# The expert gates of a product-key layer, placed by indirect adding transfers into device memory instead of by one-hot products

## The diff under test

The gate of every chosen expert goes to a matrix in device memory of 16,384 experts by 256 tokens. It is cleared beforehand with 64 transfers of 256 KB a layer, two for each weight piece of the attention stage in front. GpSimd then issues one indirect transfer for each of the 128 slots of each of the two token blocks: 128 tokens, one gate of four bytes each, added at the address that VectorE worked out. Before every 16th it waits until the earlier ones have landed, since two heads may choose the same expert. When all have landed, the matrix comes back in 64 loads of 256 KB, three ahead, and VectorE multiplies the gelu of one piece with its part ahead of that v piece. The one-hots, their products, copies and multiplications are gone, and the 128 u pieces follow one another.

In the first stage the attention is rearranged too. The scores of the groups of heads lie between the v pieces, with a mask product in a rounded format, and each group has buffers of its own. What is left behind the v pieces is the turning and weighing of each group in two steps, and the norm is split by token block, as are the first three o pieces.

```diff
 STAGES = ["diff", "peer0", "stick", "peer1", "ffn00", "rwkv", "ffn01", "kv", "ffn10", "swa", "ffn11"]
 EARLY = 72
-N_HOT, BY_ACT = 4, 3
-GATE_GROUPS = SEQ // N_HOT
+SLOTS = PH * TOPK
+GATE_KEYS, GATE_BUFS = 2, 3
+ZERO_PARTS = 64
 RAW, SPLIT = 3, 3
...
+    t.ident, t.iota, t.token = t.fixed[:, 0:P], t.fixed[:, P:2 * P], t.fixed[:, 2 * P:]
+
+    t.gates = [nc.dram_tensor(f"gates{layer}", (NKEY * NKEY * SEQ, 1), F32, kind="Internal").ap() for layer in range(2)]
...
-            p.g = [sb(c, f"pr_g{layer}{i}", [P, SEQ]) for i in range(2)]
-            with ExitStack() as c2:
-                p.hot_i = [sb(c2, f"hot_i{layer}{i}", [P, N_HOT, P]) for i in range(2)]
-                p.hot_j = [sb(c2, f"hot_j{layer}{i}", [P, N_HOT, P]) for i in range(2)]
+            p.gin = [sb(c, f"pr_gin{layer}{i}", [P, GATE_KEYS, SEQ]) for i in range(GATE_BUFS)]
...
+    def diff_scores(self, g):
+        e, s, t, d = self.e, self.s, self.t, self.t.diff
+        tb, n, heads = DIFF_GROUPS[g]
+        e.wait_ge(*s.turned_copy(("df_kt", min(g, 1), 1)))
+        if g >= 2:
+            e.wait_ge(*s.heads_s(("df_exp", g - 2)))
+        for m in range(2):
+            r, bank = slice(m * HD, (m + 1) * HD), t.bank[4 + 2 * (g % 2) + m]
+            for i, h in enumerate(heads):
+                out = bank[:, i * n:(i + 1) * n]
+                e.matmul(out, d.qt[r, h, tb * P:(tb + 1) * P], d.kt[r, h, 0:n], start=True, stop=False)
+                last = e.matmul(out, t.ident_r[:, :], d.mask_r[:, tb * SEQ:tb * SEQ + n], start=False, stop=True)
+        last.then_inc(s.heads_t.tick(("df_scores", g)), 1)
+
...
+        e.wait_ge(*s.turned_copy(("df_qt", 1, 1)))
+        e.wait_ge(*s.heads_s(("df_mask",)))
+        for j in range(KT):
+            self.rows(begin["diff", "v"] + j, (0, 1, 2, 3), xh[:, j, :], xl[:, j, :], j == 0, j == KT - 1)
+            if j == 3:
+                self.diff_scores(0)
+            if j in (2, 3):
+                tb = j - 2
+                e.wait_ge(*s.heads_v(("df_rot_k", tb)))
+                for n in range(2):
+                    self.turn4(4 + 2 * tb + n, d.k[:, tb, n * HALF:(n + 1) * HALF], ("df_kt", tb, n))
+            if j >= 4:
+                self.diff_scores(j - 3)
+        self.diff_scores(len(DIFF_GROUPS) - 1)
         e.wait_ge(*s.evac(("df_v", 1)))
-        for g, step in in_step(len(DIFF_GROUPS), 7):
+        for g, step in in_step(len(DIFF_GROUPS), 2):
             tb, n, heads = DIFF_GROUPS[g]
             if step == 0:
-                if g >= 2:
-                    e.wait_ge(*s.heads_s(("df_exp", g - 2)))
-                for m in range(2):
...
-        self.turn_split("df_ot", d.o, lambda tb: s.heads_v(("df_normed", tb)))
-        e.wait_ge(*s.turned_lo(("df_ot", 1, 1)))
-        self.product_rows(begin["diff", "o"], (4, 5, 6, 7), d.ot_hi, d.ot_lo)
+        self.turn_split("df_ot", d.o, lambda tb: s.heads_v(("df_normed", tb)), 4)
+
+        n = begin["diff", "o"]
+        for tb in range(TB):
+            e.wait_ge(*s.turned_lo(("df_ot", tb, 1)))
+            for j in range(SPLIT):
+                last = self.rows_block(n + j, tb, (0, 1, 2, 3), d.ot_hi[:, j, :], d.ot_lo[:, j, :], j == 0, False)
+                if tb:
+                    last.then_inc(s.used.tick(n + j), 1)
+        for j in range(SPLIT, KT):
+            self.rows(n + j, (0, 1, 2, 3), d.ot_hi[:, j, :], d.ot_lo[:, j, :], False, j == KT - 1)
...
+        for i in range(NKEY):
...
-            if i == EARLY // 2 + 1:
-                self.turn_chosen(layer, 0)
-        e.wait_ge(*s.experts_s(("chosen", layer, 0)))
-        self.turn_chosen(layer, 1)
...
-        for group in range(GATE_GROUPS):
-            e.wait_ge(*s.experts_v(("hot", layer, group)))
-            e.wait_ge(*s.experts_s(("hot", layer, group)))
-            if group >= 4:
-                e.wait_ge(*s.experts_v(("gated", layer, group - 4)))
-            else:
-                e.wait_ge(*s.evac(("pr_u", layer, EARLY - 4 + group)))
-            for i in range(N_HOT):
-                last = e.matmul(bank[group % 4][:, i * P:(i + 1) * P], p.hot_j[group % 2][:, i, :],
-                                p.hot_i[group % 2][:, i, :], start=True, stop=True)
-            last.then_inc(s.experts_t.tick(("gates", layer, group)), 1)
-            if group % 2 == 1:
-                up()
-        while n_up < NKEY:
-            up()
+            if i == EARLY:
+                e.wait_ge(*s.experts_s(("scores", layer, PH - 1, 1)))
+            self.cols(u + i, i % 4 + (4 if i >= EARLY else 0), xh, xl)
+        e.wait_ge(*s.evac(("pr_u", layer, EARLY - 1)))
...
             self.step(e.reciprocal(p.den[:, :], p.den[:, :]))
-            e.tensor_tensor(gate, gate, bcast(p.den[:, :], 2, TOPK), ALU.mult).then_inc(
-                s.experts_v.tick(("chosen", layer, tb)), 1)
-            yield 900.0
-
-    def multiply_gates(self, layer, group):
-        e, s, p = self.e, self.s, self.t.peer[layer]
-        n_up, t0 = keys_before(group), group * N_HOT
-        wide = self.t.bank[group % 4][:, :].rearrange("p (t i) -> p t i", t=N_HOT)
-        e.wait_ge(*s.experts_s(("copied", layer, group)))
-        if n_up > EARLY:
-            e.wait_ge(*s.experts_v(("activated", layer, n_up - 1)))
-        for lo, hi, part in ((0, EARLY, p.early), (EARLY, n_up, p.late)):
-            if hi > lo:
-                mine = part[:, 0:hi - lo, t0:t0 + N_HOT].rearrange("p i t -> p t i")
-                last = e.tensor_tensor(mine, mine, wide[:, :, lo:hi], ALU.mult)
...
-        last = e.tensor_tensor(row[:, 0:t0], row[:, 0:t0], g[:, 0:t0], ALU.mult)
-        if t0 < SEQ:
-            last = e.tensor_copy(row[:, t0:], g[:, t0:])
-        last.then_inc(s.experts_v.tick(("activated", layer, i)), 1)
+            e.tensor_tensor(p.gate[:, tb, :].rearrange("p (h k) -> p h k", h=PH), gate, bcast(p.den[:, :], 2, TOPK),
+                            ALU.mult)
+
+            self.step(e.tensor_scalar(p.sel[:, 1, :], p.sel[:, 1, :], float(NKEY * SEQ), t.token[:, tb:tb + 1], ALU.mult,
+                                      ALU.add))
+            self.step(e.scalar_tensor_tensor(p.sel[:, 1, :], p.sel[:, 0, :], float(SEQ), p.sel[:, 1, :], ALU.mult, ALU.add))
+            e.tensor_copy(p.ids[:, tb, :], p.sel[:, 1, :]).then_inc(s.experts_v.tick(("chosen", layer, tb)), 1)
+            yield 1300.0
...
-        for group in range(GATE_GROUPS):
-            t0 = group * N_HOT
-            if group >= 2:
-                e.wait_ge(*s.experts_t(("gates", layer, group - 2)))
-            for i in range(BY_ACT, N_HOT):
-                e.tensor_scalar(p.hot_i[group % 2][:, i, :], t.iota, p.slot[:, 0, t0 + i:t0 + i + 1], None, ALU.is_equal)
-            for i in range(N_HOT):
-                at = slice(t0 + i, t0 + i + 1)
-                last = e.tensor_scalar(p.hot_j[group % 2][:, i, :], t.iota, p.slot[:, 1, at], p.slot[:, 2, at],
...
-            self.activate(layer, i, SEQ)
         for i in range(NKEY):
             if i == 0:
+                self.gated(layer, 0)
+                self.gated(layer, 1)
                 self.gated_lo(layer, 0)
+            if i + 2 < NKEY:
+                self.gated(layer, i + 2)
             if i + 1 < NKEY:
                 self.gated_lo(layer, i + 1)
             self.piece(v + i)
+
+    def gated(self, layer, i):
+
+        e, s, p = self.e, self.s, self.t.peer[layer]
+        m = i // GATE_KEYS
+        e.wait_ge(*s.evac(("pr_u", layer, i)))
+        e.wait_ge(*s.gates[m % GATE_BUFS]((layer, m)))
+        e.tensor_tensor(p.key[i], p.key[i], p.gin[m % GATE_BUFS][:, i % GATE_KEYS, :], ALU.mult).then_inc(
+            s.experts_v.tick(("gated", layer, i)), 1)
 
     def gated_lo(self, layer, i):
...
+    def clear(self, layer, part):
+
+        by_expert = self.t.gates[layer].rearrange("(j x) one -> j (x one)", j=NKEY)
+        n = NKEY * SEQ // ZERO_PARTS
+        self.load(f"clear{layer}", by_expert[:, part * n:(part + 1) * n], self.t.zeros[:, :])
+
+    def experts(self, layer):
+
+        e, s, t, p = self.e, self.s, self.t, self.t.peer[layer]
+        e.wait_ge(*self.k.loaded(f"clear{layer}"))
+        for tb in range(TB):
+            e.wait_ge(*s.experts_v(("chosen", layer, tb)))
+            for n in range(SLOTS):
+                if n % TOPK == 0 and n:
+
+                    e.wait_ge(*s.placed[layer]((tb, n - 1)))
+                e.indirect_dma_start(t.gates[layer], bass.IndirectOffsetOnAxis(p.ids[:, tb, n:n + 1], 0),
+                                     p.gate[:, tb, n:n + 1], None, compute_op=ALU.add).then_inc(
+                                         s.placed[layer].tick((tb, n)), 16)
+        e.wait_ge(*s.placed[layer].last())
+        by_expert = t.gates[layer].rearrange("(j i x) one -> j i (x one)", j=NKEY, x=SEQ)
+        for m in range(NKEY // GATE_KEYS):
+            if m >= GATE_BUFS:
+                e.wait_ge(*s.experts_v(("gated", layer, (m - GATE_BUFS + 1) * GATE_KEYS - 1)))
```

(230 more changed lines are left out.)

170 lines of the change are left out of this document (41 added, 129 removed), and 1 row of the table LOADS.

## What the kernel has to compute

```python
def _peer(x, w_pq, sub_keys, u, v):
    q = (xt @ w_pq).reshape(T, PEER_HEADS, 2, PEER_HALF)
    scores = jnp.einsum('thcd,hckd->thck', q, sub_keys).astype(jnp.float32)
    s_top, i_top = lax.top_k(scores, PEER_TOPK)
    cand = s_top[:, :, 0, :, None] + s_top[:, :, 1, None, :]
    cand_ids = i_top[:, :, 0, :, None] * PEER_N_KEYS + i_top[:, :, 1, None, :]
    g_s, g_i = lax.top_k(cand.reshape(T, PEER_HEADS, PEER_TOPK * PEER_TOPK), PEER_TOPK)
    expert_ids = jnp.take_along_axis(..., g_i, axis=-1)
    gates = jax.nn.softmax(g_s, axis=-1).astype(x.dtype)
    def block(args):
        u_sel = jnp.take(u, idb, axis=0)
        h = jax.nn.gelu(jnp.einsum('td,ted->te', xblk, u_sel), approximate=False)
        v_sel = jnp.take(v, idb, axis=0)
        return jnp.einsum('te,ted->td', gb * h, v_sel)
```

## Where the time went without the edit

| | |
|---|---|
| time, median of 3 runs | 3528.98 us (3527.24 to 3556.51) |
| the profiled execution | 3551.79 us, span 3550.0 us |
| busy, share of the span | TensorE 90%, VectorE 64%, ScalarE 49%, GpSimd 1% |
| chain that ended last | TensorE 83%, VectorE 10%, ScalarE 4%, issue 2%, DMA 2% |
| TensorE matmuls of the gate products (L711) | 141.6 us busy in 1024 instructions |
| TensorE idle before them, released by the one-hots (L1845) | 93.1 us, of which 92.7 by the one-hots |
| DMA, whole span | 501.78 MB, mean 141 GB/s |

### Its profile

The page is one execution under the profiler, slowest core; times in us unless marked ns, Lnnn a source line. Parts: engine busy times, 40 slices in busy tenths (PEclk is TensorE's granted clock), DMA queues, the critical chain, the costliest instruction groups (busy, mean ns, idle before and its releaser), DMA issues.

```text
span 3550.0 us, 53943 instructions
## 1 busy us (share of the span) xinstructions
PE 3181.8 (90%) x20556; PEld 2861.2 (81%) x20556; DVE 2265.4 (64%) x4017; ACT 1728.9 (49%) x2978; POOL 27.2 (1%) x52
## 2 busy tenths in 40 slices
PE   7889987899998989977999997978888898998797
PEld 6579987888887779977988886967687797986697
DVE  4359989756665559989766665557555555555554
ACT  3245567645553544577544554445333444443443
POOL 0000000000000000000000000000000000000000
PEclk9689999999998899999999998989899898997899
DMA  5035532355554145522455554533100454551354
GB/s 182 24 113 179 188 116 84 126 189 193 193 195 170 54 143 184 185 97 89 145 189 195 192 193 146 187 132 123 40 1 31 165 185 152 187 190 69 101 190 137
DMA packets 136928, 501.78 MB, mean 141 GB/s; under 512 B 15328, under 2 KB 15344, under 8 KB 136416
## 3 DMA queue, kind: packets, MB, share of 16 engines
q1 hardware_dynamic: 131040, 477.16, 39.4%
q0 software_dynamic: 5632, 21.17, 1.8%
HBM read 497.22 MB, written 1.05 MB: 140 GB/s over the span
## 4 chain that ended last, share of the span: by engine, by line
PE 83%; DVE 10%; ACT 4%; issue 2%; DMA 2%; POOL 0%; ACTq 0%; DVEq 0%; POOLq 0%; SPq 0%
PE bank L525 12%; PE bank L527 12%; PE bank L526 12%; PE bank L538 5%; PE bank L543 5%; PE bank L541 5%; PE bank L539 5%; PE bank L540 5%; PE bank L542 5%; PE bank L711 2%; PE bank L575 2%; PE bank L576 2%; DVE hot_j L1845 2%; PE bank L961 1%; PE bank L971 1%
## 5 line engine op out<-in xcount | busy, mean ns | idle before, releaser
L1581 DVE TENSOR_TENSOR w_lo<-w_raw,w_hi 128x1024 fp32r<-128x1024 f32 x910 | 1113.1, 1224 | 630.1 <-ACT w_hi L1086 621.7
L1086 ACT ACTIVATE w_hi<-w_raw 128x1024 fp32r<-128x1024 f32 x910 | 955.9, 1051 | 363.1 <-PE bank L527 180.8
L525 PE MATMUL bank<-xt_hi,w_hi 128*128 128x256 f32 x3872 | 1100.4, 284 | 25.0 <-DVE xt_lo L1591 13.5
L526 PE MATMUL bank<-xt_lo,w_hi 128*128 128x256 f32 x3872 | 1088.2, 281 | 0.0
L527 PE MATMUL bank<-xt_hi,w_lo 128*128 128x256 f32 x3872 | 1087.9, 281 | 0.0
L525 PEld LDWEIGHTS bank<-xt_hi,w_hi 128*128 128x128 f32 x3872 | 735.4, 190 | 34.7 <-DVE xt_lo L1591 16.9
L526 PEld LDWEIGHTS bank<-xt_lo,w_hi 128*128 128x128 f32 x3872 | 735.3, 190 | 3.7
L527 PEld LDWEIGHTS bank<-xt_hi,w_lo 128*128 128x128 f32 x3872 | 735.0, 190 | 0.0
L711 PE MATMUL bank<-hot_i,hot_j 128*128 128x128 f32 x1024 | 141.6, 282 | 93.1 <-DVE hot_j L1845 92.7
L711 PEld LDWEIGHTS bank<-hot_i,hot_j 128*128 128x128 f32 x1024 | 125.7, 193 | 104.1 <-DVE hot_j L1845 104.1
L538 PE MATMUL bank<-w_hi,act_hi 128*128 128x512 f32 x512 | 199.4, 389 | 2.7 <-DVE act_lo L1871 2.7
(11 more groups left out here) (438 smaller groups left out, 4506.5 us busy)
## 6 DMA issues: line engine op xcount, KB each, us to landing
w_raw<-in_peer_u SPq DMA_DIRECT2D x256, 512.0 KB, 3.2
w_raw<-in_peer_v SPq DMA_DIRECT2D x256, 512.0 KB, 3.2
w_raw<-in_ffn_in SPq DMA_DIRECT2D x176, 512.0 KB, 3.3
w_raw<-in_ffn_out SPq DMA_DIRECT2D x88, 512.0 KB, 4.3
w_raw<-in_w_qkv SPq DMA_DIRECT2D x24, 512.0 KB, 3.5
w_raw<-in_peer_q SPq DMA_DIRECT2D x16, 512.0 KB, 3.2
w_raw<-in_rw_rk SPq DMA_DIRECT2D x16, 512.0 KB, 3.2
w_raw<-in_kv_k SPq DMA_DIRECT2D x12, 512.0 KB, 3.2
```

Source lines behind the costliest of these rows:

```text
L525: e.matmul(out, wh, xh[:, k, :], start=k == 0, stop=False)
L526: e.matmul(out, wh, xl[:, k, :], start=False, stop=False)
L1086: e.activation(self.t.hi[m % SPLIT][:, :], self.t.raw[m % RAW][:, :], ACT.Copy).then_inc(s.weights_hi.tick(m), 1)
L1581: e.tensor_tensor(t.lo[m % SPLIT][:, :], t.raw[m % RAW][:, :], t.hi[m % SPLIT][:, :].bitcast(F32), ALU.subtract).then_inc(s.weights_lo.tic ...
```

## Timing with the edit

Slower: a run takes 11.3% more time than it did.

The kernel takes 3942.61 us (3925.84 to 3947.33, four runs) where the kernel before takes 3530.46 us: 1.113 times as long, 95% interval 1.107 to 1.119. It became slower by 412 us. The profiled execution has a span of 3941.8 us, 391.8 us more than before.

What follows compares the result with a forecast made beforehand. Bound: TensorE's wait for one-hots and their products. v 38 us earlier a layer, 76 in all, plus 25 for attention, less 20 to 30 for clearing: about 70 to 80 off, shaded to 3475 us, range 3340 to 3660.

Steps and rivals of the forecast that it cites:

- The gain of the one-hots that go: Between first gate group and first v piece: TensorE no longer waits for one-hots and products, 112 us a layer, 224 us both.
- The price of a transfer: GpSimd's 256 indirect transfers a layer: 1.1 us each, twice a plain one; with landings 327 us, v near 700 us.
- The time that could cover it: From first block chosen, about 364 us, to end of u, near 626 us: about 1.0 us a transfer, landing waits included.
- The waits for landing: GpSimd's placing in each layer: 3 us at each of 15 landings, on top of the issues.
- The strongest way to the other side: Indirect adding transfer holds GpSimd 1.6 us; v near 826 us, 88 us later a layer, about 3700 us; slower 0.30 overall.
- The attention: First stage, TensorE idle 26 of 100 us: scores between v pieces should save 25 us.
- The clearing: 512 KB more per 512 KB piece on DMA: 24 pieces a stage some 10 us longer, together 20 to 30 us.
- VectorE's extra product for each v piece: In the v pieces: VectorE's extra product per piece fits under TensorE.

## Afterwards

### Why the prediction was wrong

The prediction said 3475 us, in a range of 3340 to 3660, and faster; the kernel takes 3942.61 us. The main cause is the time that GpSimd needs to issue the indirect adding transfers. In each layer 256 of them took 586 us from the first issue to the last landing, and the last u piece was out 261 us after the first issue (331 and 592 us in layer 0). Then TensorE stood still for 330 us, the rest of the placing and 5 us for loading the first gates and multiplying with them. With only the first transfer of each token block issued, and all else of the change kept, the kernel took 3287 us, 7% less than the 3541 us of the kernel before in the same comparison: the placing costs 656 us (3943 less 3287), and the rest of the change gains some 250 us.

**The gain of the one-hots that go: right.** The prediction put 112 us a layer on the gates' products and the waits for them, from TensorE's pitch of 0.119 us a matmul. With one transfer a block, the stretch from the first gelu of a u piece to the first product of a v piece shrank from 474.8 to 361.4 us in layer 0, by 113 us, and in layer 1 from 471.5 to 361.5 us, by 110 us.

**The price of a transfer: the step that failed.** The prediction took twice the issue of a plain 128-row load, 1.1 us, for each of 256 transfers, with 45 us for landings on top, and so 327 us a layer; the runs showed 586 us. The time that could cover it was right: 262 us were reckoned from the first chosen block to the end of u, and 261 us measured. The measured row has three parts that the 1.1 us should have held. The issue itself is 1.54 us where VectorE is quiet. A gap of 0.30 us stands between any two. And beside VectorE's pass over a weight piece an issue grows to 2.52 us: with that pass cut to 8 of 1024 columns for the u pieces, the issue stayed at 1.54 us among them too, the stretching of a layer fell from 75 to 7 us, and the kernel took 3815 us, 128 us less. By the sum: 256 x 1.54 = 394 us, 75 us of stretching (468.6 less 394), 83 us of gaps and 34 us of landings make 586 us. The plain load was a bad neighbour to scale from: it takes no addresses from a tile, does not add, and its issue hardly varies (0.54 us in the mean for the 128 loads of gates, 0.61 at most).

**What in the transfer costs.** The prediction had no term for it. With plain writes in place of adding ones the issue fell to 0.96 us and the kernel to 3569 us, so the adding accounts for 374 of the 656 us: 297 us in the issues themselves (512 x 0.58), most of the rest in less stretching. With 64 tokens instead of 128 a transfer, the quiet issue fell by only 0.14 us: it is paid for the most part by the transfer, not by the index. So it is the count of transfers, 512, and their adding that make the cost.

**The waits for landing: near.** Estimated 45 us a layer, measured 34 us (14 waits, and the last landing).

**The strongest way to the other side: right in kind, too small.** It was named as a transfer that holds GpSimd for 1.6 us, with v from 826 us on and 3700 us in all. Its own terms make 819 us (364 + 256 x 1.6 + 45), not 826. The quiet issue is indeed 1.54 us. It left out the gap and the stretching, 158 us a layer (83 + 75). In layer 0 v started at 922 us, although the first block was chosen 33 us earlier than reckoned.

**The attention: direction right, gain larger. The clearing: no cost stands out.** The prediction put 25 us on the new order of the attention and took back 20 to 30 us for clearing two matrices. In sum the first stage became 31.9 us shorter with its clearing in it. The stretch that holds the v pieces of layer 0 and the stick-breaking attention with the other clearing took 576.1 us before, and 566 to 585 us in the five kernels that clear: a cost of 10 us would not show in that scatter. The DMA engines did carry more, with a share of 0.85 and 306 GB/s in the first 66 us where the kernel before had 0.61 and 195 GB/s. The window of the first 66 us, columns by engine, then clock, DMA share and GB/s:

```profile
0.00:66.00 66.00, 49.80 (x211) 40.70 (x212) 30.72 (x32) 24.77 (x31) 22.51 (x45) 1.00 0.85 306
```

What the order of the attention brings without the clearing was not measured by itself.

**VectorE's extra product for each v piece: right.** The 128 v pieces took 347 us before and 349 us after.

### What to carry to other kernels

Price a transfer that GpSimd issues by its own kind: count the transfers, take issue and gap from a row of the same kind (indirect, adding, with the other engines running), and set the product against the work that is to cover it. Here 256 transfers of 2.29 us, all in, stood against 261 us of cover, which had room for 1.0 us each. An engine that shows 1% in the profile before has no row that prices its new work, and then the range must be wide on the side of the unknown, or the new operation measured alone first.

### What the runs showed of the hardware

An indirect transfer's issue on GpSimd that begins inside a VectorE instruction with two inputs from SBUF ends some 1.41 us after that instruction has ended: 2.52 us in all where it began 0.1 us into the pass over a weight piece, 1.54 us without, and the two engines fall into step. That it is not the length of the VectorE instruction alone shows in the trace in which VectorE's pass over the u pieces was cut short and the choosing went on. The five issues that began inside a TENSOR_TENSOR of the choosing, of 2.28 or 2.29 us and with two inputs, took 2.30 to 3.57 us and ended 1.41 or 1.42 us after it. The two that began inside a TENSOR_REDUCE of 2.28 us, with one input, kept 1.54 us. The timelines of GpSimd and VectorE there:

```profile
404.46 2.34 POOL L2225 DMA_INDIRECT gates<-pr_gate,pr_ids  x1 [0.30 <-issue]
408.95 1.54 POOL L2225 DMA_INDIRECT gates<-pr_gate,pr_ids  x1 [0.30 <-issue]
410.80 3.57 POOL L2225 DMA_INDIRECT gates<-pr_gate,pr_ids  x1 [0.30 <-issue]
...
403.11 2.28 DVE L1784 TENSOR_TENSOR pr_eq<-pr_eq,pr_idxf 128x2048 f32<-128x2048 f32 x1
407.26 2.28 DVE L1786 TENSOR_REDUCE pr_sel<-pr_eq 128x128 f32<-128x2048 f32 x1
410.66 2.29 DVE L1782 TENSOR_TENSOR pr_eq<-pr_gabf,fixed 128x2048 f32<-128x2048 f32 x1
```

The Trainium skill, page "SBUF — State Buffer", section "Who interferes with whom", says that a VectorE instruction with two SBUF inputs contends with a GpSimd instruction that reads SBUF and not with one that only writes it. These traces agree, as far as they go: the indirect issue, which takes its addresses from a tile, stretched by 0.98 us. Plain issues of the clearing, which need no addresses from a tile, took their usual 1.07 us for two when they began inside such a pass. That it is the reading of the addresses that waits is argued from this and not shown. The timelines of GpSimd and VectorE in the changed kernel:

```profile
50.87 1.07 POOL L2187 DMA_DIRECT2D gates<-zeros  x2 [1.73 <-PE bank L548]
...
50.51 1.23 DVE L1538 TENSOR_TENSOR w_lo<-w_raw,w_hi 128x1024 fp32r<-128x1024 f32 x1
```

Adding costs in the issue itself, 1.54 against 0.96 us, and it loads the DMA engines too: behind the u pieces, where nothing else moved, their mean busy share was 0.21 with adding transfers (600 to 700 us in layer 0) and 0.03 with plain ones, of 128 gates of four bytes each. The window behind u with plain writes, for the indirect transfers' tile alone (VectorE, GpSimd, clock, DMA share, GB/s):

```profile
590.00:720.00 130.00, 0.00 (x0) 90.87 (x95) 0.50 0.03 4
```

Why the issue of an adding transfer takes longer was not settled; but it is no backlog of earlier ones: with VectorE's pass cut short, the first three, after 133 us without any, took 1.67, 1.55 and 1.53 us.
